# Summing the experts' rows into their tokens: products with a row-to-token matrix on TensorE in place of rows stored to HBM and read back

## What was changed

After two steps TensorE forms, for each of the 8 half tiles (128 tokens by 512 columns), the sum over the two steps of a product: `spread[s]` (128 rows by 512 tokens, with the pair's weight where the row belongs to the token, else zero) times `yb[s]`. VectorE adds each of the 8 results from PSUM into `x2`. `add_up` stands in the even steps, from step 2 on, after the gate and up products and the transposes of the next rows, and ahead of the transposes of the hidden rows and of down; the last one follows the last step. The weights of the rows are laid out in the order of the steps by one more sum of 8 products (`list_sum(proj_ps[1], 1)`). Gate and up now have one PSUM bank in place of two. The scatter, `y_dram`, the loads from it and VectorE's weighted adds are gone.

```diff
+        iota_tok = place("late", T)
+        both_hot = iota_tok[:, 0:NT * N_EXP].rearrange("p (i e) -> p i e", i=NT)
+        hot_sum = iota_tok[:, NT * N_EXP:2 * NT * N_EXP].rearrange("p (i e) -> p i e", i=NT)
+        spread = [gate_sb[:, s, :] for s in range(2)]
...
+        row_vals = place("late", 2 * LIST_STEP).rearrange("p (b v) -> p b v", v=2)
+        row_now = place("late", 4)
...
-        GU_BANK = (bank[2], bank[3])
+        GU_BANK = bank[2]
+        SUM_BANK = (bank[3], proj_ps[1])
+        SUM_ORDER = [(i, half) for i in range(NT) for half in range(2)]
         out_ring = [w_ring[1][:, D * i:D * i + D] for i in range(NT)]
-        yg = [w_ring[0][:, D * i:D * i + D] for i in range(4)]
...
-            for s in range(2):
-                sp.wait_ge(y_stored[s], 16 * ((n_valid + 1 - s) // 2))
-            for i in range(NT):
-                for s in range(2):
-                    if i >= 2:
-                        sp.wait_ge(x3_ready, i - 1)
-                    sp.dma_start(yg[2 * (i % 2) + s], y_dram[T * s + P * i:T * s + P * i + P, :]).then_inc(yg_loaded[i % 2], 16)
...
+            pool.iota(iota_tok, pattern=[[1, T]], base=0, channel_multiplier=0, allow_small_or_imprecise_dtypes=True).then_inc(tok_iota, 1)
...
-            def scatter(q, s, n):
-                pool.wait_ge(y_ready, 2 * q + 2)
-                pool.tensor_copy(step_dst[s][:], row_list[:, bass.ds(q + LIST_STEP, 1)]).then_inc(ids_ready, 1)
-                pool.wait_ge(ids_ready, n + 1)
-                pool.sem_inc(passed)
-                pool.indirect_dma_start(out=y_dram, out_offset=bass.IndirectOffsetOnAxis(ap=step_dst[s][:], axis=0),
-                                        in_=yb[s], in_offset=None, bounds_check=2 * T - 1, oob_is_err=False)\
-                    .then_inc(y_stored[s], 16)
             for s in range(AHEAD):
                 gather(s, s, s)
             for s in range(AHEAD):
                 pool.wait_ge(xg_turned, s + 1)
-                gather(s + AHEAD, s, AHEAD + 2 * s)
-                scatter(s, s % 2, AHEAD + 2 * s + 1)
+                gather(s + AHEAD, s, s + AHEAD)
             with pool.Fori(1, N_STEP // AHEAD) as it:
                 for s in range(AHEAD):
                     q = AHEAD * it + s
                     with pool.If(q < n_valid):
                         pool.wait_ge(xg_turned, q + 1)
-                        gather(q + AHEAD, s, 2 * q + AHEAD)
-                        scatter(q, s % 2, 2 * q + AHEAD + 1)
+                        gather(q + AHEAD, s, q + AHEAD)
...
+            def list_sum(ps, v):
+                pe.wait_ge(list_terms, 2 + v)
+                for s in range(2):
+                    for i in range(NT):
+                        mm = pe.matmul(ps[:, 0:LIST_STEP], in_row[:, s, i, :], list_term[v][:, s, i], start=(s == 0 and i == 0),
+                                       stop=(s == 1 and i == NT - 1))
+                mm.then_inc(list_added, 1)
+            list_sum(bank[2], 0)
+            list_sum(proj_ps[1], 1)
...
-            def step(q, s):
+            def add_up(pair, steps):
+                pe.wait_ge(spread_ready, steps)
+                pe.wait_ge(y_ready, 2 * steps)
+                for o, (i, half) in enumerate(SUM_ORDER):
+                    if not (isinstance(pair, int) and pair == 0 and o < 2):
+                        pe.wait_ge(added, 8 * pair + max(o - 1, 0))
+                    for s in range(2):
+                        mm = pe.matmul(SUM_BANK[o % 2][:], spread[s][:, P * i:P * i + P], yb[s][:, 512 * half:512 * half + 512],
+                                       start=(s == 0), stop=(s == 1))
+                    mm.then_inc(summed, 1)
+            def step(q, s, pair):
                 pe.wait_ge(xgT_ready, q + 1)
@@ -1064,10 +1067,12 @@
                     pe.wait_ge(gu_loaded[k_half], 32 * COLS * q + 32 * COLS)
                     for k in range(KD // 2 * k_half, KD // 2 * k_half + KD // 2):
                         for c in range(COLS):
-                            mm = pe.matmul(GU_BANK[s % 2][BLK * c:BLK * c + BLK, :], xgT[s % 2][:, k, BLK * c:BLK * c + BLK],
+                            mm = pe.matmul(GU_BANK[BLK * c:BLK * c + BLK, :], xgT[s % 2][:, k, BLK * c:BLK * c + BLK],
                                            w_wide[c][:, :, k, :], start=(k == 0), stop=(k == KD - 1))
                     mm.then_inc((gu_half_done, gu_done)[k_half], 1)
                 turn_rows(q + 1, (s + 1) % AHEAD)
+                if s % 2 == 0 and not (isinstance(q, int) and q == 0):
+                    add_up(pair - 1, q)
                 pe.wait_ge(hid_ready, q + 1)
                 for j in range(2):
                     mm = pe.transpose(proj_ps[0][:, P * j:P * j + P], e_hid[:, j:F_EXP:2], ident[:])
@@ -1085,12 +1090,13 @@
             turn_rows(0, 0, True)
             for s in range(AHEAD):
-                step(s, s)
+                step(s, s, s // 2)
             with pe.Fori(1, N_STEP // AHEAD) as it:
                 for s in range(AHEAD):
                     q = AHEAD * it + s
                     with pe.If(q < n_valid):
-                        step(q, s)
+                        step(q, s, AHEAD // 2 * it + s // 2)
+            add_up(last, n_valid)
...
-                act.wait_ge(x3_ready, i + 1)
+                act.wait_ge(added, 8 * last_pair + (2 * i + 2))
...
+            d(dve.tensor_tensor(flat(list_term[1]), flat(in_step), along(pair_s.rearrange("p s i -> p (s i)"), LIST_STEP), ALU.mult), list_terms)
+            d(dve.tensor_copy(row_vals[:, :, 0], row_list))
+            dve.wait_ge(list_added, 2)
+            d(dve.tensor_copy(row_vals[:, :, 1], proj_ps[1][:, 0:LIST_STEP]))
+            dve.wait_ge(tok_iota, 1)
...
+            def add_rows(pair, which):
+                for o in which:
+                    i, half = SUM_ORDER[o]
+                    part = x2[:, i, 512 * half:512 * half + 512]
+                    dve.wait_ge(summed, 8 * pair + (o + 1))
+                    dve.tensor_tensor(part, part, SUM_BANK[o % 2][:], ALU.add).then_inc(added, 1)
+            def step_dve(q, s, pair):
                 dve.wait_ge(gu_act, q + 1)
-                dve.tensor_tensor(e_hid, e_act, GU_BANK[s][:, F_EXP:2 * F_EXP], ALU.mult).then_inc(hid_ready, 1)
-                if not first:
-                    dve.wait_ge(y_stored[s], 8 * (q - s))
+                dve.tensor_tensor(e_hid, e_act, GU_BANK[:, F_EXP:2 * F_EXP], ALU.mult).then_inc(hid_ready, 1)
+                if s == 0 and not (isinstance(q, int) and q == 0):
+                    add_rows(pair - 1, range(2 * NT))
+                dve.tensor_copy(row_now[:, 2 * s:2 * s + 2], row_vals[:, bass.ds(q, 1), :].rearrange("p b v -> p (b v)")).then_inc(now_ready, 1)
+                if s == 0:
+                    dve.memset(spread[1], 0.0).then_inc(now_ready, 1)
+                dve.wait_ge(now_ready, 3 * pair + 2 + s)
+                dve.tensor_scalar(spread[s], iota_tok, row_now[:, 2 * s:2 * s + 1], row_now[:, 2 * s + 1:2 * s + 2], ALU.is_equal, ALU.mult).then_inc(spread_ready, 1)
                 for half in range(2):
                     c = slice(512 * half, 512 * half + 512)
                     dve.wait_ge(down_done, 2 * q + half + 1)
                     dve.tensor_tensor(yb[s][:, c], bank[4 + half][:], bc_gate2[:, c], ALU.mult).then_inc(y_ready, 1)
             for s in range(2):
-                step_dve(s, s, True)
+                step_dve(s, s, 0)
             with dve.Fori(1, N_STEP // 2) as it:
                 for s in range(2):
                     q = 2 * it + s
                     with dve.If(q < n_valid):
-                        step_dve(q, s, False)
+                        step_dve(q, s, it)
             def last_norm(i):
                 v = slice(NT + i, NT + i + 1)
@@ -1838,10 +1862,7 @@
                 d(dve.scalar_tensor_tensor(out_ring[i], x2[:, i, :], f_rstd[:, v], bc_final, ALU.mult, ALU.mult), out_ready_)
             for i in range(NT):
-                a, b = yg[2 * (i % 2)], yg[2 * (i % 2) + 1]
-                dve.wait_ge(yg_loaded[i % 2], 32 * (i // 2 + 1))
-                d(dve.scalar_tensor_tensor(x2[:, i, :], a, pair_s[:, i, 0:1], x2[:, i, :], ALU.mult, ALU.add))
-                d(dve.scalar_tensor_tensor(x2[:, i, :], b, pair_s[:, i, 1:2], x2[:, i, :], ALU.mult, ALU.add), x3_ready)
+                add_rows(last_pair, range(2 * i, 2 * i + 2))
```

More of the change, by code:

```diff
@@ L95, in build @@
           w_router, router_bias, w_expert_gate, w_expert_up, w_expert_down, final_norm_w,
-          h2_dram, y_dram, stat_dram, weight_dram, mod_dram, out):
+          h2_dram, stat_dram, weight_dram, mod_dram, out):
     x_dram = x.rearrange("a (i p) d -> p (a i) d", p=P)
@@ L134, in build @@
         step_of_blk, col_of_blk = apart[0:N_EXP, 0:N_BLK].bitcast(F32), sb("col_of_blk", [N_EXP, N_BLK])
-        entry = sb("entry", [P, 2, 2, NT])
+        entry = sb("entry", [P, 2, NT])
         rows = sb("rows", [N_ROWS, P])
@@ L367, in build @@
```

(72 more changed lines are left out.)

## The program it belongs to

```python
def moe_ffn(h, w_router, router_bias, w_gate, w_up, w_down):
    ...
    wts = wts / jnp.sum(wts, axis=-1, keepdims=True)
    ...
    def expert_block(args):
        xb, e = args
        hid = jax.nn.silu(xb @ w_gate[e]) * (xb @ w_up[e])
        return hid @ w_down[e]
    ys = lax.map(expert_block, (xs, blk_e)).reshape(n_rows, d)
    out = jnp.zeros((n_tok, d), h.dtype).at[row_tok].add(ys * row_w[:, None].astype(h.dtype))

# in reference():
    x = x + g2[:, None, :] * moe_ffn(h, ...)
return rms_norm(x, final_norm_w)
```

## The kernel as it stood

| | |
|---|---|
| median of 3 runs | 1586.42 us (1584.87 to 1588.09) |
| the profiled execution | 1587.97 us, its span 1586.0 us |
| mean granted TensorE clock | 0.935 |
| TensorE busy | 1350.2 us, 85% of the span |
| VectorE / ScalarE / GpSimd busy | 415.9 / 301.9 / 64.4 us |
| first load of an expert's weights issued | at 1202.12 us |
| last product of down begins | at 1550.23 us |
| stretch 1200 to 1586 us: moved by DMA | 140.67 MB, 364 GB/s on average |

### Profiler output for the unedited kernel

How to read it: one execution, slowest core, us unless ns; L and a number is a source line. 1 busy time by engine, 2 the same in 40 slices (tenths; PEclk the granted TensorE clock), 3 DMA queues, 4 the chain that set the end, 5 groups by cost and what they waited for, 6 DMA issues and landing times.

```text
span 1586.0 us, 14956 instructions
## 1 busy us (share of the span) xinstructions
PE 1350.2 (85%) x5502; PEld 653.1 (41%) x5502; DVE 415.9 (26%) x849; ACT 301.9 (19%) x581; POOL 64.4 (4%) x122
## 2 busy tenths in 40 slices
PE   5999998988899999999999999999983567767661
PEld 2444544434444555544455555644452122222120
DVE  1003334334463773300201023111254000000004
ACT  2114122222363231201302031100110000000002
POOL 2000000000000000000000010000001011101110
PEclk9999999988999999999999999999995888987996
DMA  9123232122131212112211212152116999999994
GB/s 347 54 83 129 107 106 87 34 93 106 55 118 41 80 41 79 67 53 71 89 53 55 92 44 78 48 191 93 60 54 245 407 380 394 388 414 357 401 397 165
DMA packets 98950, 244.00 MB, mean 154 GB/s; under 512 B 8912, under 2 KB 34768, under 8 KB 93776
## 3 DMA queue, kind: packets, MB, share of 16 engines
q1 hardware_dynamic: 92080, 229.95, 39.2%
q0 software_dynamic: 5904, 11.14, 2.0%
q10 hardware_dynamic: 912, 2.16, 0.4%
HBM read 303.45 MB, written 12.12 MB: 199 GB/s over the span
## 4 chain that ended last, share of the span: by engine, by line
PE 72%; DMA 14%; DVE 5%; SPq 4%; ACT 3%; issue 2%; ACTq 0%; DVEq 0%; POOLq 0%; POOL 0%
PE proj_ps L748 20%; PE proj_ps L765 14%; PE proj_ps L745 12%; DMA branchT<-in_w_expert_up 11%; PE proj_ps L770 7%; PE bank L1067 4%; PE bank L1016 3%; SPq L503 3%; DMA w_ring<-in_w_in 1%; PE bank L904 1%; PE bank L870 1%; PE bank L1082 1%; PE proj_ps L664 1%; PE bank L974 1%; PE bank L843 1%
## 5 line engine op out<-in xcount | busy, mean ns | idle before, releaser
L748 PE MATMUL proj_ps<-hT,w_ring 128*128 128x512 f32 x736 | 325.9, 603 | 2.7 <-DMA w_ring<-in_w_in 2.7
L765 PE MATMUL proj_ps<-hT,w_ring 128*128 128x512 f32 x512 | 226.1, 594 | 2.0 <-ACT arena L1135 1.1
L1067 PE MATMUL bank<-w_ring,arena 128*32 128x512 f32 x480 | 143.4, 753 | 84.5 <-DMA branchT<-in_w_expert_up 83.3
L748 PEld LDWEIGHTS proj_ps<-hT,w_ring 128*128 128x128 f32 x736 | 141.2, 194 | 180.0 <-issue 176.0
L745 PE MATMUL proj_ps<-w_ring,hT 128*128 128x512 f32 x448 | 199.0, 603 | 5.0 <-DMA w_ring<-in_w_in 2.8
L765 PEld LDWEIGHTS proj_ps<-hT,w_ring 128*128 128x128 f32 x512 | 95.7, 190 | 117.2 <-issue 113.2
L1067 PE MATMUL bank<-hT,arena 128*32 128x512 f32 x240 | 143.2, 753 | 0.0
L1067 PE MATMUL bank<-branchT,arena 128*32 128x512 f32 x240 | 143.2, 753 | 0.0
L745 PEld LDWEIGHTS proj_ps<-w_ring,hT 128*128 128x128 f32 x448 | 101.1, 227 | 100.4 <-issue 79.0
L770 PE MATMUL proj_ps<-branchT,w_ring 128*128 128x512 f32 x256 | 115.1, 592 | 0.0
L1067 PEld LDWEIGHTS bank<-w_ring,arena 128*32 128x32 f32 x480 | 31.7, 133 | 192.2 <-DMA branchT<-in_w_expert_up 99.3
(11 more groups left out here) (395 smaller groups left out, 1253.4 us busy)
## 6 DMA issues: line engine op xcount, KB each, us to landing
w_ring<-in_w_in SPq DMA_DIRECT2D x18, 2048.0 KB, 7.6
w_ring<-in_w_expert_gate SPq DMA_DIRECT2D x60, 512.0 KB
w_ring<-in_w_expert_up SPq DMA_DIRECT2D x60, 512.0 KB
arena<-in_w_expert_down SPq DMA_DIRECT2D x30, 1024.0 KB
branchT<-in_w_expert_down SPq DMA_DIRECT2D x30, 1024.0 KB
w_ring<-in_w_ada SPq DMA_DIRECT2D x10, 2048.0 KB, 9.3
w_ring<-in_w_in SPq DMA_DIRECT2D x16, 1024.0 KB, 5.2
hT<-in_w_expert_gate SPq DMA_DIRECT2D x30, 512.0 KB
```

The lines of the kernel that those rows point to most:

```text
L748: mm = pe.matmul(ps[:], w[:, k, P * m:P * m + P], hT[:, k, :], start=(k == 0), stop=(k == KD - 1))
L765: mm = pe.matmul(proj_ps[0][:], g_slot[slot][:, k, c0:c0 + P], hT[:, k, :], start=(k == 0), stop=(k == KD - 1))
L1067: mm = pe.matmul(GU_BANK[s % 2][BLK * c:BLK * c + BLK, :], xgT[s % 2][:, k, BLK * c:BLK * c + BLK], w_wide[c][:, :, k, :], start=(k == 0), ...
```

## Measured

Run time went up by 2.2%.

The changed kernel took 1622.84 us (median of 4 runs, 1621.28 to 1625.32) against 1586.76 us before (4 runs, 1584.87 to 1588.09): a ratio of 1.0223, 95% interval 1.021 to 1.0236, slower by 36 us. The spans of the two profiled executions are 1620.0 and 1586.0 us, 34.0 us apart. The kernel before was timed again beside each group of experiments, with medians of 1587.7 and 1587.9 us, so a comparison between groups is good to about 1 us.

What follows compares the result with a forecast made beforehand. The prediction took the experts' steps to be bound by the loads of weights. Its terms summed as 1586 - 9 - 9 + 12 + 8 + 5 + 13 = 1606 us, 8 times in 10 between 1588 and 1622.

Steps and rivals of the forecast that it cites:

- The end of the kernel: After the last down products: 25 us of scatter, read-back and adds give way to a tail of some 16, 9 less.
- The sum in the last step: Step 14: nothing is left to load, so the sum ahead of its down costs all 13 us.
- The scatter: In the experts' steps: its 4.2 MB of writes, about 10 us of a saturated stream, are removed; 9 us counted.
- The other six sums: Even steps before 14: each sum delays down's release some 14 us; idle DMA of 12, 8 and 5 us expected.
- the 5: Even steps other than 4, 10 and 14: 5 us of idle DMA in all; queued loads hide the delay.

## Review

### Why the prediction was wrong

The prediction was 1606 us, 1588 to 1622, and the time was 1622.84: the direction was right, the change of 20 us was 36, and the range was missed at its slow end, by 0.8 us. The main cause of the outcome: seven times TensorE does 13.7 us of products in one piece between parts of a step whose end releases the next loads of weights, and the stream of weights, which sets the pace, runs dry meanwhile (4 GB/s from 1397 to 1400 us in step 6, while in the kernel before 404 to 414 GB/s moved as step 6 went from gate and up to down). With the seven sums left out and all else of the change kept, the kernel took 1564.1 us in place of 1622.8: they cost 58.7 us, more than the whole change gained elsewhere. Term by term:

- **The end of the kernel, 9 us gained: right.** The stretch from the last scaling to the end went from 32.1 to 23.7 us, 8.4 us less.
- **The sum in the last step, 13 us lost: right.** No loads are left there, and it cost 12.8 us (19.3 against 6.4 us from the end of gate and up to the last scaling).
- **The scatter, 9 us gained: too small.** It was priced by its 4.2 MB at the stream's rate of 398 GB/s (10.5 us, of which 9 were counted, with no reason given). With the scatters alone left out of the kernel before, the time fell by 19.3 us, 15.7 us of it in the steps by the spans. So the term was short by 6.7 us, on the side of a faster kernel.
- **The other six sums, 12 + 8 + 5 = 25 us lost: the step that failed is the 5.** The prediction held that the delay "is hidden" where the stream still has loads queued, and gave 12 us to step 4, 8 to a second step (10) in which it saw no queue, and 5 to the other four even steps together. By the traces of the kernel with and without the seven sums the last scaling came 57.8 us later, 12.8 of it in step 14, so the six cost 45.0 us. By the starts of the second half of gate and up they divide into 10.2 in step 4 and 12.6 in step 10, which is near the 20 foreseen, and 4.0, 6.8, 4.4 and 7.3 in steps 2, 6, 8 and 12, which is 22.5 in place of 5. A queue covers a delay only up to its own length. With only four of the eight half tiles summed, 6.9 us in one piece, those four steps lost nothing that can be seen; with six, 10.3 us, they lost 2 us each; with all eight, 13.7 us, 5.6 each. So their queue covers some 8 us of a sum, and the prediction took it to cover nearly all of it. (Ahead of the down load 12 gate and up loads were queued in these four steps, 8 in steps 4 and 10.) In step 6 SyncE issued nothing for 15.1 us and the DMA engines went from 1.03 to 0.01.

The terms as measured are -8.4 (end), -15.7 (scatter), +0.3 (the rest of the change in the steps, within the noise), +12.8 (step 14) and +45.0 (the other six sums), together +34.0 us. They add up to the difference of the spans because all are cut from the same spans; the medians give a separate check, 58.7 us for the seven sums against 12.8 + 45.0 = 57.8. The two mis-sized terms are +20 and -7 us.

A rival reading, that TensorE has too much work in the steps, is ruled out: with each sum cut into two halves of 6.9 us, one ahead of gate and up and one ahead of down, the same products took 1593.6 us. Moving the whole sum does not help either: ahead of gate and up it took 1618.5 us, as there it holds back the gate and up loads (nothing issued from 1271.3 to 1288.7 us) where it had held back the down load.

The Trainium skill, DMA: Bandwidth & Descriptors, section "Anatomy of one DMA — SWDGE (gpsimd) path", says that DMA engines do not wait on semaphores: the issuing sequencer does, and the engines just consume what is queued. The traces agree, here for SyncE's queue: its wait for down held up every load behind it for 15.1 us in step 6, and the engines worked on for the first 10 us of that and moved only 4 GB/s from 1397 to 1400 us.

### What to carry to other kernels

In a kernel bound by a stream of loads into single buffers, TensorE's idle time is not free for the taking: new work there costs what is longer than the loads queued at that moment, in each place where its end releases a load. So read from the queue's timeline how long the issue may pause before the DMA share falls, in every such step and not in one: here it was some 8 us in four steps, and much less in the two whose queue held 8 loads in place of 12. Cut the work into pieces shorter than that, set at several places. And price a transfer that runs beside a saturated stream by leaving it out in a run, not by its bytes.

### What the runs showed of the hardware that was not expected

- The scatter of 4 KB rows cost more than its share of the DMA engines. From 1212 to 1510 us the software queue took 6.9% of the engines' time with it and 3.9% without, which is 9 us, while the steps became 15.7 us shorter. In that stretch lie 12 of the 14 scatters that come ahead of the last scaling, so all 14 take some 10 us (an estimate by that share). About 2 us of the 15.7 lie ahead of the first scatter (the second half of gate and up of step 0 started at 1231.10 in place of 1233.07), which leaves some 3 to 4 us that the runs do not explain; whether writes to HBM slow the reads beside them was not tried.

```profile
q1 hardware_dynamic: 24837, 108.79, 93.1%
q0 software_dynamic: 4176, 7.87, 6.9%
```

  The queues' view (packets, MB, share of 16 engines) of that stretch is above for the kernel before, and below for the one without its scatters.

```profile
q1 hardware_dynamic: 26148, 114.10, 96.7%
q0 software_dynamic: 2592, 4.20, 3.9%
```

- The extra work kept TensorE's clock up. Over 1300 to 1350 us the granted clock was 0.86 before, 0.86 too with the seven sums left out of the changed kernel, and 0.93 with them. The second half of gate and up took 5.2 to 6.5 us in ten of the 15 steps before, and 3.64 us in the other five; in the changed kernel it took 3.6 us in 14 of the 15. In step 7 of the kernel before, TensorE did nothing from 1378.13 to 1382.08 us; its first product still took 0.64 us, the next ones 1.04 to 1.07, and the granted clock was 0.51, the lower of the two levels (1.2 of 2.4 GHz):

```profile
1383.00:1386.00 3.00, 3.00 (x20) 0.73 (x16) 0.00 (x0) 0.00 (x0) 0.23 (x1) 0.51 1.03 411
```

  One instruction of the gate and up products took 753 ns in the mean before, 709 with the seven sums left out and 681 with them. Whether that gave any time back was not measured by itself; the stream of loads set the pace.
